# Prompt attention with one head per round instead of two, and score multiplications on the queries' own 64 rows

## The chip, the cores and the metric

The kernel runs on one core of one Trainium2 chip. The metric is the device time of one launch in microseconds (us): the median of three runs before the change was 2295.22 us (2295.04 to 2303.36). Of the five engines three matter here: TensorE (PE: multiplications and transposes, which write PSUM), VectorE (DVE) and ScalarE (ACT). Each works through its own instructions in the order in which the program lists them and waits at semaphores for the others. PSUM has eight banks per partition; a bank holds 512 float32 columns.

## The reference, cut to what matters

One layer of an encoder: projections, two kinds of attention, an output projection and an expert layer. The change touches the attention of the prompt, 512 tokens, in 4 blocks of 128 queries, with 8 heads of each kind:

```python
def stick_breaking_block(q, k, v, q_pos, k_pos):              # group A, heads of 64
    z = jnp.einsum('bqhd,bkhd->bhqk', q, k).astype(jnp.float32) * (SB_HEAD_DIM ** -0.5)
    valid = k_pos[None, :] < q_pos[:, None]
    log_keep = jnp.where(valid, jax.nn.log_sigmoid(-z), 0.0)
    tail = lax.cumsum(log_keep, axis=3, reverse=True) - log_keep
    a = jnp.where(valid, jnp.exp(jax.nn.log_sigmoid(z) + tail), 0.0)
    return jnp.einsum('bhqk,bkhd->bqhd', a.astype(v.dtype), v)

for i in range(T // Q_BLOCK):                                  # query block i sees keys 0 to (i + 1) * 128
    sb_parts.append(stick_breaking_block(sb_q[:, lo:hi], sb_k[:, :hi], sb_v[:, :hi], qp, kp))
    s = (jnp.einsum('bqhn,bkhn->bhqk', q_nope[:, lo:hi], k_nope[:, :hi])      # group B
         + jnp.einsum('bqhr,bkr->bhqk', q_rope[:, lo:hi], krope[:, :hi]))
    p = chunk_causal_softmax(s, qp, kp)
    mla_parts.append(jnp.einsum('bhqk,bkhv->bqhv', p.astype(v_mla.dtype), v_mla[:, :hi]))
```

The same stage also multiplies out the 32 remaining column blocks of the conditioning, `silu(c) @ w_ada`, because its weights can be streamed in meanwhile.

## The kernel before

The kernel is eight phases with a barrier of all engines between them. The change touches the end of one (`phase_latents`, which makes the latent projections) and one whole phase (`phase_prompt_attention`). In both all arithmetic is float32, and the trace shows each float32 product as two passes of TensorE; a transpose is one pass for each block of 128 x 128.

`phase_prompt_attention` runs 16 rounds, `ROUNDS` being 4 query blocks times 4 pairs of heads. A round of query block i works on W = 128(i+1) keys for two heads j = 0, 1, and each engine's order is written out by hand. In the order of the program TensorE does in each round:

- `transposes(r, pr, ...)` (L915): the softmax weights `pr` of both heads to PSUM banks 4 and 5
- `mla_scores(r + 1)` (L903, L905): the next round's group B scores with their mask, to banks 2 and 3
- `values(r, vm, pT, ...)` (L927): the copied transposes `pT` against the values, the two heads in the lower and the upper 64 partitions of bank 7
- `sb_scores(r + 1)` (L892, L894): the next round's group A scores, to banks 0 and 1
- `conditioning(r)` (L939): 16 products, 32 passes, on a 1 MB piece of `w_ada`
- `transposes(r, t2, ...)` (L915): the stick-breaking weights of both heads, again to banks 4 and 5
- `values(r, vt, aT, ...)` (L927): as above, to bank 6

Between a transpose and the `values` that use it, both banks must be copied to SBUF: ScalarE copies head 0's (L866), VectorE head 1's (L972). ScalarE's round is the exponential of the stick-breaking logits (L875), the softmax exponentials of the next round (L858), three activations for its softplus (L846, L848, L850), one output copy and the copies of transposes. VectorE's round is two scans (L1002), the logits (L1004), a row maximum (L963), the reciprocal and scaling of the softmax (L978, L981), the rest of softplus (L984) and copies.

The group A queries lie in `qT` with two heads stacked, head 2c in partitions 0 to 63 of column block c and head 2c+1 in 64 to 127, and `kT` likewise. To multiply one head alone, GpSimd makes two copies in `phase_latents`, `qz[0]` and `qz[1]` (L618, L624), each with the other head's 64 rows zero, so that the score product runs over all 128 rows.

Of the kernel before, what the change touches and what calls it, by code (L numbers as in the profile page):

```python
# [26 lines left out]
ALU = mybir.AluOpType  # L27
# [4 lines left out]
P = 128  # L32
# [513 lines left out]
def phase_latents(nc, A, env):  # L546
# [17 lines left out]
    qz = [sb(f"qz{j}", 46 + 8 * j, [P, SBW // P, SEQ]) for j in range(2)]  # L564
# [4 lines left out]
    env["env"].update(ckvT=ckvT, qmT=qmT, kmT=kmT, vm=vm, krT=krT, qabsT=qabsT, qz=qz)  # L569
# [4 lines left out]
    qz_ready = sem("qz_ready")  # L574
# [24 lines left out]
    with nc.Block() as block:  # L599
# [195 lines left out]
def phase_prompt_attention(nc, A, env):  # L795

    sb, sem, PS, C, ident = (env[k] for k in ("sb", "sem", "PS", "C", "ident"))
    stat, qz, kT, vt, qmT, kmT, vm = (env[k] for k in ("stat", "qz", "kT", "vt", "qmT", "kmT", "vm"))
# [8 lines left out]
    peak, total, inverse = stat[:, 3, 0:2], stat[:, 4, 0:2], stat[:, 5, 0:2]  # L807
# [7 lines left out]
             "mT_psum aT_psum mT0 mT1 aT0 aT1 om_psum os_psum om_out os_out").split()  # L815
# [4 lines left out]
    assert 2 * R == NREST  # L820

    def W(r):
        return (ROUNDS[r][0] + 1) * P

    with nc.Block() as block:
        @block.sync
        def _(sp):
            for r in range(R):
                if r >= 2:

                    sp.wait_ge(S["ada_psum"], r - 1)
                c0 = (2 * KD + 2 * r) * P
                sp.dma_start(wada[r % 2][:], A["w_ada"][0].rearrange("(k p) m -> p k m", p=P)[:, :, c0:c0 + 2 * P]).then_inc(wada_in[r % 2], 16)
# [6 lines left out]
        def _(act):  # L840
            def softplus(r):
                w = W(r)
                act.wait_ge(S["z_psum"], r + 1)
                if r:
                    act.wait_ge(S["tail"], 2 * r)
                act.activation(t1[:, :, 0:w], PS[:, 0:2, 0:w], ACT.Abs).then_inc(S["z_abs"], 1)  # L846
                act.wait_ge(S["z_abs"], r + 1)
                act.activation(t1[:, :, 0:w], t1[:, :, 0:w], ACT.Exp, scale=-1.0).then_inc(S["soft1"], 1)  # L848
                act.wait_ge(S["soft1"], r + 1)
                act.activation(t1[:, :, 0:w], t1[:, :, 0:w], ACT.Ln, bias=1.0).then_inc(S["soft2"], 1)  # L850

            def softmax(r):
                w = W(r)
                act.wait_ge(S["s_bias"], r + 1)
                if r:
                    act.wait_ge(S["mT_psum"], r)
                for j in range(2):
                    act.activation(pr[:, j, 0:w], PS[:, 2 + j, 0:w], ACT.Exp, bias=peak[:, j:j + 1], scale=MLA_SCALE,  # L858
                                   accum_out=total[:, j:j + 1]).then_inc(S["p_exp"], 1)

            def transposed(r, dst, psum, done, used):
                i = ROUNDS[r][0]
                act.wait_ge(S[psum], r + 1)
                if r:
                    act.wait_ge(S[used], r)
                act.activation(dst[:, 0, 0:i + 1, :], PS[:, 4, 0:W(r)].rearrange("p (k n) -> p k n", n=P), ACT.Copy).then_inc(S[done], 1)  # L866


            act.preload_act_table_set("natural_log_exp_and_others")
            softmax(0)  # L870
            softplus(0)
            transposed(0, pT, "mT_psum", "mT0", "om_psum")
            for r, (i, hp) in enumerate(ROUNDS):
                act.wait_ge(S["logit"], r + 1)
                act.activation(t2[:, :, 0:W(r)], t2[:, :, 0:W(r)], ACT.Exp).then_inc(S["a_ready"], 1)  # L875
                if r + 1 < R:
                    softmax(r + 1)
                    softplus(r + 1)
                act.wait_ge(S["om_psum"], r + 1)
                act.activation(omT[:, hp, i * P:(i + 1) * P], PS[:, 7, 0:P], ACT.Copy).then_inc(S["om_out"], 1)  # L880
                transposed(r, aT, "aT_psum", "aT0", "os_psum")
                if r + 1 < R:
                    transposed(r + 1, pT, "mT_psum", "mT0", "om_psum")

        @block.tensor
        def _(pe):
            def sb_scores(r):
                i, hp = ROUNDS[r]
                if r:
                    pe.wait_ge(S["logit"], r)  # L890
                for j in range(2):
# [5 lines left out]
            def mla_scores(r):  # L897
# [1454 lines left out]
```

## Time and profile before

| | us |
|---|---|
| median of 3 runs | 2295.22 |
| profiled execution | 2298.71 |
| its span, first to last instruction | 2296.9 |
| prompt attention, first score product to the last step on the conditioning | 267.66 to 446.62 |
| TensorE busy over the whole span | 2065.3 |
| VectorE, ScalarE, GpSimd busy | 1607.1, 820.0, 912.6 |

The profiled execution took 2298.71 us, 3.5 us more than the median; its span is 1.8 us shorter than its time. Prompt attention is 179 us of the span, 8%. In the profile a label such as `128*64` in a TensorE row gives rows and columns of the array that the weights take: `128*128` uses all of it, `64*128` 64 rows, `128*64` 64 columns. TensorE's times overlap by design: a pass starts before the one before it has ended, and the last pass of a group shows some 0.27 us although the next may start 0.11 us after it. Lengths of stages are therefore read from start to start.

### The profile page before, as it was taken

To read this page: it belongs to the slowest core of one execution; us is meant where nothing else is said; L and a number is where in the kernel's file an instruction comes from. 1 tells how busy PE (TensorE), PEld (TensorE's weight loads), DVE (VectorE), ACT (ScalarE), POOL (GpSimd) and SP (SyncE) were. 2 spreads that over 40 slices of the span, in tenths; PEclk is the share of its full clock that TensorE was granted. 3 is DMA by queue.
4 is the path that set the end of the run, shared out by engine and by line. 5 is a ranking of instruction groups with operands and counts; after the bars stand their busy time and mean duration, and the time that the engine had idled before them with its cause. 6 is when DMAs were issued, how large, how long until landed. Compare 5 with 4: busy or idle time off the path is not lost.

```text
span 2296.9 us, 35086 instructions
## 1 busy us (share of the span) xinstructions
PE 2065.3 (90%) x12507; PEld 1803.2 (79%) x12507; DVE 1607.1 (70%) x3202; ACT 820.0 (36%) x1542; POOL 912.6 (40%) x684
## 2 busy tenths in 40 slices
PE   6997899777799994577899999999999999999997
PEld 6895587655556994466799998998899899999996
DVE  2423256443324999997788888888888888888887
ACT  2313245333322111698233333333334333333333
POOL 0001000000000252200677766777677766777763
PEclk9998899999999997799999999999999999999998
DMA  8211132253250000335999999999999999999995
GB/s 276 88 44 54 49 117 92 89 169 121 96 222 1 2 1 1 156 146 219 349 368 357 371 350 367 353 373 357 356 369 360 367 347 372 354 373 362 361 367 188
DMA packets 193927, 537.68 MB, mean 234 GB/s; under 512 B 19845, under 2 KB 76458, under 8 KB 191658
## 3 DMA queue, kind: packets, MB, share of 16 engines
q1 hardware_dynamic: 119808, 267.53, 32.7%
q0 software_dynamic: 73728, 268.47, 30.6%
q8 instruction: 45, 0.74, 0.1%
q10 hardware_dynamic: 298, 0.55, 0.1%
q14 instruction: 48, 0.39, 0.1%
HBM read 505.35 MB, written 31.15 MB: 234 GB/s over the span
## 4 chain that ended last, share of the span: by engine, by line
PE 44%; DVE 6%; DMA 6%; issue 2%; DVEq 1%; SPq 0%; ACT 0%; POOL 0%; POOLq 0%
PE PS L2214 20%; PE PS L2226 19%; DMA u<-in_u_experts 5%; PE PS L2203 4%; DVE second L1968 2%; DVE first L1967 1%; DVE first L1963 1%; DVE rows L2263 1%; DMA gates<-stage 1%; DVE v_l L2304 0%; DVE vacc L2277 0%; PE PS L1984 0%; POOL rows L1878 0%; ACT uT_h L2138 0%; DVEq L1968 0%
## 5 line engine op out<-in xcount | busy, mean ns | idle before, releaser
L1878 POOL DMA_INDIRECT rows<-in_v_experts,eidx x256 | 424.2, 1657 | 76.8 <-issue 70.7
L2214 PE MATMUL PS<-h_hi,uT_h 128*128 128x384 f32 x1024 | 355.8, 347 | 0.0
L1878 POOL DMA_INDIRECT rows<-in_u_experts,eidx x256 | 272.8, 1066 | 206.7 <-POOLq L160 140.3
L2214 PE MATMUL PS<-h_hi,uT_l 128*128 128x384 f32 x1024 | 345.3, 337 | 0.0
L2214 PE MATMUL PS<-h_lo,uT_h 128*128 128x384 f32 x1024 | 344.4, 336 | 0.0
L2277 DVE SCALAR_TENSOR_TENSOR vacc<-rows,egate,vacc 128x1024 f32<-128x1024 f32 x254 | 329.5, 1297 | 2.2
L2253 DVE TENSOR_TENSOR uT_l<-PS,uT_h 128x512 fp32r<-128x512 f32 x256 | 177.1, 692 | 202.5 <-ACT uT_h L2138 202.5
L2263 DVE SCALAR_TENSOR_TENSOR rows<-rows,htok 128x1024 f32<-128x1024 f32 x256 | 312.4, 1225 | 0.0
L2226 PE MATMUL PS<-v_h,a_h 128*128 128x512 f32 x768 | 311.0, 405 | 0.0
L2226 PE MATMUL PS<-v_l,a_h 128*128 128x512 f32 x768 | 300.0, 391 | 0.0
L2138 ACT ACTIVATE uT_h<-PS 128x512 fp32r<-128x512 f32 x256 | 153.1, 598 | 362.3 <-PE PS L2203 362.1
L2226 PE MATMUL PS<-v_h,a_l 128*128 128x512 f32 x768 | 238.1, 391 | 0.0
L2131 POOL TENSOR_TENSOR gl<-gl,gt 128x384 f32<-128x384 f32 x128 | 134.8, 1053 | 221.6 <-ACT gl L2182 221.5
L2214 PEld LDWEIGHTS PS<-h_lo,uT_h 128*128 128x128 f32 x1024 | 194.2, 190 | 0.0
L2214 PEld LDWEIGHTS PS<-h_hi,uT_h 128*128 128x128 f32 x1024 | 194.0, 189 | 0.0
L2214 PEld LDWEIGHTS PS<-h_hi,uT_l 128*128 128x128 f32 x1024 | 193.6, 189 | 0.0
L2182 ACT ACTIVATE gl<-PS 128x384 f32<-128x384 f32 x128 | 62.9, 491 | 334.1 <-PE PS L2214 334.1
L1651 POOL TENSOR_TENSOR hot<-hot,topf 128x4096 bf16<-128x4096 bf16 x4 | 28.4, 7096 | 385.2 <-DVE hot L1826 385.2
L2203 PE MATMUL PS<-const,u 128*128 128x128 f32 x1024 | 156.3, 275 | 20.4 <-DMA u<-in_u_experts 8.9
L2226 PEld LDWEIGHTS PS<-v_h,a_l 128*128 128x128 f32 x768 | 144.2, 188 | 31.3
L2226 PEld LDWEIGHTS PS<-v_l,a_h 128*128 128x128 f32 x768 | 144.8, 189 | 25.8
L2226 PEld LDWEIGHTS PS<-v_h,a_h 128*128 128x128 f32 x768 | 144.4, 188 | 26.2
(355 smaller groups left out, 3575.5 us busy)
## 6 DMA issues: line engine op xcount, KB each, us to landing
u<-in_u_experts SPq DMA_DIRECT2D x128, 512.0 KB, 8.6
vraw<-in_v_experts SPq DMA_DIRECT2D x128, 512.0 KB, 6.1
gt<-gates SPq DMA_DIRECT2D x32, 768.0 KB, 9.6
gates<-stage SPq DMA_DIRECT2D x5, 4096.0 KB, 11.5
wada_b<-in_w_ada SPq DMA_DIRECT2D x16, 1024.0 KB, 5.2
wada<-in_w_ada SPq DMA_DIRECT2D x8, 1024.0 KB, 8.6
kc<-in_cache_sb_k SPq DMA_DIRECT2D x8, 1024.0 KB, 7.5
vc<-in_cache_sb_v SPq DMA_DIRECT2D x8, 1024.0 KB, 5.5
```

The lines of the kernel that those rows point to most:

```text
L1651: sync(pool.tensor_tensor(hot[:], hot[:], topf[t % 2][:].unsqueeze(3).broadcast_to((P, NQ, TOPK, TOPK)), ALU.mult))
L1878: pool.indirect_dma_start(out=rows[slot][:], out_offset=None, in_=A["u_experts" if kind == "u" else "v_experts"][0], in_offset=bass.Indire ...
L1968: dve.tensor_tensor(second[g][:], C["iota"].unsqueeze(1).broadcast_to((P, G, NKEYS)), sel[:, 1, bass.ds(token, G)].unsqueeze(2).broadcast_ ...
L2131: pool.tensor_tensor(act_by_block, act_by_block, gt[e][:, :, c, :], ALU.mult).then_inc(S["weighed"], 1)
L2138: act.activation(uT[q % 2][HI][:, 4 * b:4 * b + 4, :], PS[:, 0, :].rearrange("p (k n) -> p k n", k=4), ACT.Copy).then_inc(S["uT_hi"], 1)
L2182: act.activation(gl[q % 2][:], PS[:, 1, 0:DN], ACT.Gelu).then_inc(S["gelu"], 1)
L2203: mm = pe.transpose(PS[:, 0, j * P:(j + 1) * P], u[q % UR][:, k * P:(k + 1) * P], ident)
L2214: mm = pe.matmul(PS[:, 1, 0:DN], uT[q % 2][w][:, k, :], h[m][:, k, :], start=k == 0 and (w, m) == PASSES[0], stop=k == KD - 1 and (w, m) = ...
L2226: mm = pe.matmul(PS[:, 2 + 2 * t + b, :], a[q % 2][w][:, t * P:(t + 1) * P], v[q % 2][m][:, b * 512:(b + 1) * 512], start=fresh and (w, m) ...
L2253: dve.tensor_tensor(uT[q % 2][LO][:, 4 * b:4 * b + 4, :], PS[:, 0, :].rearrange("p (k n) -> p k n", k=4), uT[q % 2][HI][:, 4 * b:4 * b + 4 ...
L2263: dve.scalar_tensor_tensor(out=row[:], in0=row[:], scalar=1.0, in1=htok[:, t, :], op0=ALU.mult, op1=ALU.mult, accum_out=dots[:, t, j:j + 1 ...
L2277: dve.scalar_tensor_tensor(out=vacc[:, t, :], in0=row[:], scalar=egate[:, t, j:j + 1], in1=vacc[:, t, :], op0=ALU.mult, op1=ALU.add).then_ ...
```

## The change

A round is now one head (32 rounds, n, with j = n % 2), and every buffer that held two heads in one instruction is used half by half. Scores are issued two rounds ahead: `mla_scores(n + 2)` and `sb_scores(n + 2)` stand in round n, into the bank of the same j. The copies of transposes go by head: ScalarE copies `pT` and `aT` of the even rounds, VectorE those of the odd ones, each on a semaphore of its own (`pT_out[j]`, `aT_out[j]`). `conditioning(n)` does 8 products instead of 16. The output copies (L880, L990 before) are still one for each pair of heads. The zero-padded copies `qz` and GpSimd's work on them are gone: the score product takes the 64 rows of its head from `qT` and `kT`.

```diff
-    qz = [sb(f"qz{j}", 46 + 8 * j, [P, SBW // P, SEQ]) for j in range(2)]
...
             pool.memset(krpad[:, :, 0:HD], 0.0).then_inc(pad_zero, 1)
-            for j in range(2):
-                pool.memset(qz[j][:], 0.0).then_inc(qz_ready, 1)
-            pool.wait_ge(qz_ready, 2)
-            for j in range(2):
-                own = slice(j * HD, (j + 1) * HD)
-                if j:
-                    pool.wait_ge(qz_ready, 3)
-                pool.tensor_copy(qz[j][own], qT[own, :, 0:SEQ]).then_inc(qz_ready, 1)
...
-    ROUNDS = [(i, hp) for i in range(PT) for hp in range(H // 2)]
+    ROUNDS = [(i, h) for i in range(PT) for h in range(H)]
...
+            def softplus(n):
+                w, j = W(n), n % 2
+                act.wait_ge(S["z_psum"], n + 1)
+                if n >= 2:
+                    act.wait_ge(S["tail"], n - 1)
+                act.activation(t1[:, j, 0:w], PS[:, j, 0:w], ACT.Abs).then_inc(S["z_abs"], 1)
...
+            for n in range(2):
+                softmax(n)
+                softplus(n)
+            transposed(0, pT, "mT_psum", pT_out, "om_psum")
+            for n in range(R):
+                w, j = W(n), n % 2
+                act.wait_ge(S["logit"], n + 1)
+                act.activation(t2[:, j, 0:w], t2[:, j, 0:w], ACT.Exp).then_inc(S["a_ready"], 1)
+                if n + 2 < R:
+                    softmax(n + 2)
+                    softplus(n + 2)
+                if j:
+                    attended(n)
+                    if n + 1 < R:
+                        transposed(n + 1, pT, "mT_psum", pT_out, "om_psum")
+                else:
+                    transposed(n, aT, "aT_psum", aT_out, "os_psum")
...
-                for j in range(2):
-                    pe.matmul(PS[:, j, 0:W(r)], qz[j][:, hp, i * P:(i + 1) * P], kT[:, hp, 0:W(r)], start=True, stop=False)
-
-                    mm = pe.matmul(PS[:, j, i * P:(i + 1) * P], ident, C["drop"], start=False, stop=True)
-                mm.then_inc(S["z_psum"], 1)
+                own = slice(j * HD, (j + 1) * HD)
+                if n >= 2:
+                    pe.wait_ge(S["logit"], n - 1)
+                pe.matmul(PS[:, j, 0:W(n)], qT[own, h // 2, i * P:(i + 1) * P], kT[own, h // 2, 0:W(n)], start=True, stop=False)
+
+                pe.matmul(PS[:, j, i * P:(i + 1) * P], ident, C["drop"], start=False, stop=True).then_inc(S["z_psum"], 1)
...
+            for n in range(2):
+                sb_scores(n)
+                mla_scores(n)
+            for n in range(R):
+                transposes(n, pr, "p_ready", aT_out, n // 2, "mT_psum")
+                if n + 2 < R:
+                    mla_scores(n + 2)
+                values(n, vm, pT, pT_out, "om_out", 7, "om_psum")
+                if n + 2 < R:
+                    sb_scores(n + 2)
+                conditioning(n)
+                transposes(n, t2, "a_ready", pT_out, n // 2 + 1, "aT_psum")
+                values(n, vt, aT, aT_out, "os_out", 6, "os_psum")
...
+            start(0)
+            start(1)
             weights(0)
...
+            for n in range(R):
+                w, j = W(n), n % 2
+
+                dve.wait_ge(S["soft"], n + 1)
+                if n >= 2:
+                    dve.wait_ge(S["aT_psum"], n - 1)
                 last = w - 1
...
+                dve.tensor_tensor_scan(t2[:, j, last::-1], C["ones"][:, 0:1].broadcast_to((P, w)), t1[:, j, last::-1], 0.0, ALU.mult, ALU.add
+                                       ).then_inc(S["tail"], 1)
+                dve.wait_ge(S["tail"], n + 1)
+                dve.tensor_tensor(t2[:, j, 0:w], PS[:, j, 0:w], t2[:, j, 0:w], ALU.subtract).then_inc(S["logit"], 1)
+                if j:
+                    transposed(n, pT, "mT_psum", pT_out, "om_psum")
+                elif n:
+                    attended(n - 1)
+                if n + 2 < R:
+                    start(n + 2)
+                if n + 1 < R:
+                    weights(n + 1)
+                if j:
+                    transposed(n, aT, "aT_psum", aT_out, "os_psum")
             attended(R - 1)
```

How this stands in TensorE's queue is seen in the last query block, from the values of group B to those of group A. Before (`pT,vm` are group B's values, `kT,qz` the group A scores, `const` with no second name the mask, `cT,wada_b` the conditioning, `const,t` the transposes of the stick-breaking weights, `aT,vt` the values of group A, `const,pr` the next round's softmax weights):

```order
L927 MATMUL PS<-pT,vm 64x128 x8
L892 MATMUL PS<-kT,qz_1330 128x512
L894 MATMUL PS<-const 128x128
L892 MATMUL PS<-kT,qz_1331 128x512
L894 MATMUL PS<-const 128x128
L939 MATMUL PS<-cT,wada_b_1843 128x99 x16
L915 MATMUL PS<-const,t_1838 128x128 x8
L927 MATMUL PS<-aT,vt 64x128 x8
L915 MATMUL PS<-const,pr 128x128 x8
```

The same stretch of TensorE's queue after the change, for one of the two heads:

```order
L924 MATMUL PS<-pT,vm 64x128 x4
L894 MATMUL PS<-kT,qT 128x512
L896 MATMUL PS<-const 128x128
L935 MATMUL PS<-cT,wada_b_1834 128x99 x8
L914 MATMUL PS<-const,t_1830 128x128 x4
L924 MATMUL PS<-aT,vt 64x128 x4
L914 MATMUL PS<-const,pr 128x128 x4
```

What was one pass through this list for two heads is now two passes with half of each group. Nothing stands between the transposes of `t` and the values that need their copies, before as after.

ScalarE in the last query block before, one round (`t` first is the exponential of the logits, `pr,stat` the softmax, the three rows behind it softplus, `omT` an output copy, `aT` and `pT` copies of transposes):

```order
L875 ACTIVATE t_1838<-t_1838 128x1024
L858 ACTIVATE pr,stat<-PS,stat 128x512 x2
L846 ACTIVATE t_1837<-PS 128x1024
L848 ACTIVATE t_1837<-t_1837 128x1024
L850 ACTIVATE t_1837<-t_1837 128x1024
L880 ACTIVATE omT<-PS 128x128
L866 ACTIVATE aT<-PS 128x512
L866 ACTIVATE pT<-PS 128x512
```

ScalarE there after the change, from the softmax of an even round to the end of the odd one behind it:

```order
L853 ACTIVATE pr,stat<-PS,stat 128x512
L842 ACTIVATE t_1829<-PS 128x512
L844 ACTIVATE t_1829<-t_1829 128x512
L846 ACTIVATE t_1829<-t_1829 128x512
L860 ACTIVATE aT<-PS 128x512
L875 ACTIVATE t_1830<-t_1830 128x512
L853 ACTIVATE pr,stat<-PS,stat 128x512
L842 ACTIVATE t_1829<-PS 128x512
L844 ACTIVATE t_1829<-t_1829 128x512
L846 ACTIVATE t_1829<-t_1829 128x512
L865 ACTIVATE omT<-PS 128x128
L860 ACTIVATE pT<-PS 128x512
```

The copy of `aT` stands right behind a softplus, as it did, but only in every second round; in the others VectorE makes it.

## Rows read from the trace of the kernel before

**Rows 1.** Busy time by stretch: start:end, length, busy of each engine, PEclk, DMA.
```profile
262.00:264.00 2.00, 2.00 (x11) 2.00 (x11) 0.69 (x1) 0.00 (x0) 0.00 (x0) 0.50 0.00 0
300.00:330.00 30.00, 28.45 (x230) 25.32 (x229) 16.74 (x41) 14.68 (x39) 0.00 (x0) 1.00 0.42 139
```
**Rows 2.** TensorE's waits from 284 to 434 us: total, times, longest.
```profile
PE PS L927 <- ACT aT L866: 9.0, 14, 0.9
PE PS L927 <- DVE aT L972: 0.5, 1, 0.5
```
**Rows 3.** Timeline of TensorE, a round of query block 3: start us, length us.
```profile
406.53 1.09 PE L915 MATMUL PS<-const,pr 128*128 128x128 f32 x8
...
409.72 1.58 PE L927 MATMUL PS<-pT,vm 128*64 128x128 f32 x16
411.23 1.13 PE L892 MATMUL PS<-kT,qz 128*128 128x512 f32 x2
...
413.49 3.71 PE L939 MATMUL PS<-cT,wada_b 128*128 128x99 f32 x32
417.04 1.04 PE L915 MATMUL PS<-const,t 128*128 128x128 f32 x8
418.91 1.55 PE L927 MATMUL PS<-aT,vt 128*64 128x128 f32 x16 [0.83 <-ACT aT L866]
420.39 1.09 PE L915 MATMUL PS<-const,pr 128*128 128x128 f32 x8
```
**Rows 4.** Timeline of TensorE, a round of query block 0.
```profile
292.43 0.39 PE L903 MATMUL PS<-kmT,qmT 96*128 96x128 f32 x2
...
293.42 0.44 PE L927 MATMUL PS<-pT,vm 128*64 128x128 f32 x4
293.79 0.49 PE L892 MATMUL PS<-kT,qz 128*128 128x128 f32 x2
...
294.78 3.71 PE L939 MATMUL PS<-cT,wada_b 128*128 128x99 f32 x32
298.33 0.38 PE L915 MATMUL PS<-const,t 128*128 128x128 f32 x2
299.14 0.44 PE L927 MATMUL PS<-aT,vt 128*64 128x128 f32 x4 [0.43 <-ACT aT L866]
```
**Rows 5.** Timeline of TensorE, parts of query blocks 1 and 2.
```profile
324.37 0.60 PE L915 MATMUL PS<-const,t 128*128 128x128 f32 x4
325.53 0.66 PE L927 MATMUL PS<-aT,vt 128*64 128x128 f32 x8 [0.56 <-ACT aT L866]
326.12 0.66 PE L915 MATMUL PS<-const,pr 128*128 128x128 f32 x4
...
377.53 0.82 PE L915 MATMUL PS<-const,t 128*128 128x128 f32 x6
379.04 1.12 PE L927 MATMUL PS<-aT,vt 128*64 128x128 f32 x12 [0.70 <-ACT aT L866]
380.09 0.87 PE L915 MATMUL PS<-const,pr 128*128 128x128 f32 x6
```
**Rows 6.** Timeline of TensorE, start of the first round and of the second.
```profile
267.66 0.77 PE L892 MATMUL PS<-kT,qz 128*128 128x128 f32 x2 [1.65 <-PEq L160]
...
284.80 0.44 PE L915 MATMUL PS<-const,pr 128*128 128x128 f32 x2
```
**Rows 7.** Groups of ScalarE's instructions in the next phase: busy us, mean ns.
```profile
L1186 ACT ACTIVATE st<-st 128x528 f32<-128x528 f32 x8 | 5.1, 642 | 0.3
```
**Rows 8.** Timeline of GpSimd in the latent phase.
```profile
190.74 3.83 POOL L624 COPY qz<-qT 64x2048 f32<-64x2048 f32 x2
```
**Rows 9.** Timeline of VectorE in the same stretch.
```profile
192.79 1.82 DVE L740 TENSOR_SCALAR stat<-stat 128x5 f32<-128x5 f32 x1 [6.95 <-ACT junk L632]
194.51 0.16 DVE L741 TENSOR_SCALAR stat<-stat 128x5 f32<-128x5 f32 x1
```

More of the change, by code:

```diff
@@ L806, in phase_prompt_attention @@
     pT = sb("pT", 14, [P, 2, PT, P])
-    peak, total, inverse = stat[:, 3, 0:2], stat[:, 4, 0:2], stat[:, 5, 0:2]
+    peak, total, inverse = ([stat[:, row, j:j + 1] for j in range(2)] for row in (3, 4, 5))
     wada = [sb(f"wada_b{i}", (66, 123.5)[i], [P, KD, 2 * P]) for i in range(2)]
@@ L827, in _ @@
         def _(sp):
-            for r in range(R):
+            for r in range(R // 2):
                 if r >= 2:
-                    sp.wait_ge(S["ada_psum"], r - 1)
+                    sp.wait_ge(S["ada_psum"], 2 * (r - 1))
                 c0 = (2 * KD + 2 * r) * P
@@ L840, in _ @@
         def _(act):
[L841 to L850, printed above, removed]
@@ L869, in _ @@
-            act.preload_act_table_set("natural_log_exp_and_others")
[L870 to L883, printed above, removed]
+            def softplus(n):
[4 more added lines that the diff above has]
+                act.activation(t1[:, j, 0:w], PS[:, j, 0:w], ACT.Abs).then_inc(S["z_abs"], 1)
+                act.wait_ge(S["z_abs"], n + 1)
+                act.activation(t1[:, j, 0:w], t1[:, j, 0:w], ACT.Exp, scale=-1.0).then_inc(S["soft1"], 1)
+                act.wait_ge(S["soft1"], n + 1)
+                act.activation(t1[:, j, 0:w], t1[:, j, 0:w], ACT.Ln, bias=1.0).then_inc(S["soft2"], 1)
@@ new lines, in mla_scores, with transposes @@
+            def mla_scores(n):
+                i, h = ROUNDS[n]
+                j = h % 2
+                if n >= 2:
+                    pe.wait_ge(S["p_exp"], n - 1)
+                pe.matmul(PS[:, 2 + j, 0:W(n)], qmT[:, h, i * P:(i + 1) * P], kmT[:, h, 0:W(n)], start=True, stop=False)
+                pe.matmul(PS[:, 2 + j, i * P:(i + 1) * P], C["chunk_row"][0:QK, :], C["chunk_col"][0:QK, :], start=False, stop=True
+                          ).then_inc(S["s_psum"], 1)
+            def transposes(n, src, need, freed, count, done):
+                j = n % 2
+                pe.wait_ge(S[need], n + 1)
+                if count:
+                    pe.wait_ge(freed[j], count)
+                for k in range(ROUNDS[n][0] + 1):
+                    mm = pe.transpose(PS[:, 4 + j, k * P:(k + 1) * P], src[:, j, k * P:(k + 1) * P], ident)
+                mm.then_inc(S[done], 1)
@@ L929, in values, with conditioning @@
+            def values(n, v, wT, turned, free, bank, done):
+                i, h = ROUNDS[n]
+                j = h % 2
+                pe.wait_ge(turned[j], n // 2 + 1)
+                if n >= 2:
+                    pe.wait_ge(S[free], n // 2)
+                for k in range(i + 1):
+                    mm = pe.matmul(PS[j * HD:(j + 1) * HD, bank, 0:P], v[:, k, h * HD:(h + 1) * HD], wT[:, j, k, :],
+                                   start=k == 0, stop=k == i)
                 mm.then_inc(S[done], 1)
-            def conditioning(r):
+            def conditioning(n):
+                r, j = divmod(n, 2)
@@ L945, in _ @@
[L945 to L954 removed]
+                for k in range(KD):
+                    mm = pe.matmul(PS[:, 6, P + n * NC_:P + (n + COPIES) * NC_], wada[r % 2][:, k, j * P:(j + 1) * P],
+                                   cT[:, k, :].unsqueeze(1).broadcast_to((P, COPIES, NC_)), start=k == 0, stop=k == KD - 1)
@@ L974, in weights @@
-            def weights(r):
-                w = W(r)
-                start(r)
-                dve.wait_ge(S["p_exp"], 2 * (r + 1))
-                dve.reciprocal(inverse, total).then_inc(S["p_inv"], 1)
-                dve.wait_ge(S["p_inv"], r + 1)
-                for j in range(2):
-                    dve.tensor_scalar(pr[:, j, 0:w], pr[:, j, 0:w], inverse[:, j:j + 1], None, ALU.mult).then_inc(S["p_ready"], 1)
-                dve.wait_ge(S["soft2"], r + 1)
-                dve.scalar_tensor_tensor(out=t1[:, :, 0:w], in0=PS[:, 0:2, 0:w], scalar=0.0, in1=t1[:, :, 0:w],
-                                         op0=ALU.max, op1=ALU.add).then_inc(S["soft"], 1)
```

156 lines of the change are left out of this document (52 added, 104 removed).

## The prediction

> **What bounds the stage now.** I first read the busy time by stretch [rows 1]: from 300 to 330 us TensorE is busy 28.45 of 30, VectorE 16.74, ScalarE 14.68, and TensorE's granted clock is 1.00, the 2.4 GHz level. Then the list of waits [rows 2]: over the 150 us in which the rounds run evenly TensorE waits 15 times, 9.5 us in all, every time for a copy of the transposed stick-breaking weights. It never waits for a score, a softmax or a scan. So the stage is bound by TensorE's own queue plus one short wait per round; scores two rounds ahead can only remove waits that the list doesn't have. What the change is worth is therefore what it does to the length of TensorE's queue and to that one wait.
>
> The timelines give the pieces, read from start to start. In query block 3 [rows 3] a round lasts 420.39 - 406.53 = 13.86 us. A lone pass costs 0.11: the 32 of conditioning take 298.33 - 294.78 = 3.55 [rows 4].
>
> **The change, term by term**, per old round (two new rounds), for query blocks 0, 1, 2, 3 in this order.
>
> *Values, one head at a time.* Each head's values use 64 of the array's columns. In block 3 two heads' 16 passes take 411.23 - 409.72 = 1.51 and 420.39 - 418.91 = 1.48, less than 16 x 0.11 = 1.76: the second head's passes begin beside the first's. In blocks 0, 1 and 2 the pair takes 0.37 [rows 4], 326.12 - 325.53 = 0.59 and 380.09 - 379.04 = 1.05 [rows 5]. Alone a head pays its passes in full and a change of shape behind them, which I price at 0.10: in block 0 the group B scores take 293.42 - 292.43 = 0.99 and the group A scores 294.78 - 293.79 = 0.99, where 8 passes are 0.89, and each of these stretches holds one change between the values' 64 columns and wider tiles. Two heads alone: 2 x (2, 4, 6, 8 passes x 0.11 + 0.10) = 0.64, 1.08, 1.52, 1.96. The loss is 0.27, 0.49, 0.47, 0.46, and there are two such stages: +0.54, +0.98, +0.94, +0.93. Bounds: 0, should the overlap survive with other passes between the heads, and 0.10 more per stage.
>
> *Changes of shape.* Each of the two score stretches holds one per old round, then two: +0.20 everywhere. Bounds 0 and 0.40.
>
> *The second wait.* Transposes to values lasts 0.81 [rows 4], 1.16, 1.51 [rows 5], 1.87 [rows 3]. With one head the transposes are half (2, 4, 6, 8 passes become 1, 2, 3, 4), the copy of a bank and its two signals stay: 0.70, 0.94, 1.18, 1.43. But it comes twice: 1.40, 1.88, 2.36, 2.86. That is +0.59, +0.72, +0.85, +0.99. Behind the waiting values stand the next round's transposes and all else that TensorE does; nothing in its queue can go ahead. Below: 0, if something filled the second wait; above, see the first rival.
>
> *The 64-row scores.* The trace has no change from 64 rows to 128 without a wait in it. The nearest rows are the changes from 64 columns, 0.10, and those from 96 rows: in block 0, 8 score passes of 96 rows and their two neighbours fit the 0.99 without a second loss. The new program has one such change per head, from score to mask. I take 0.10, as for the other half-array shape: +0.20. Bounds 0 and 0.40. The pass itself I leave at its price; the two score stretches of block 0, one of 96 rows and one of 128, both take 0.99, so rows are not what a pass is paid by.
> The Trainium skill, page TensorEngine Tiling (Array Packing), Key Properties, says that a change of tiling mode, as against a change of tile, drains TensorE. By it the score's 64 rows are a mode of their own, the 0.20 is due; by the 96-row rows it would be 0, and the total below would be 3 us less.
>
> *What hides.* VectorE and ScalarE get twice the instructions at half the width. ScalarE's copy for an even head stands behind softplus for two rounds on, three instructions of some 0.64 at 528 columns [rows 7], 1.93, which starts when the score is out; TensorE meanwhile does 16 passes of conditioning and four transposes, 16 x 0.11 + 0.44 = 2.2. So the copy is just not late in block 3, and well in time in block 0, where softplus is shorter and conditioning is not. VectorE has 13 us of slack in 30. The `w_ada` pieces are as many and as large, and each buffer is freed after its second half: SyncE's queue does not change.
>
> *GpSimd's padding.* It runs in the phase before and looks hidden, since nobody waits for it by name. But VectorE's L740 on 5 numbers takes 1.82 us, its twin L741 0.16 [rows 9], and it ends with GpSimd's copies at 190.74 + 3.83 = 194.57 [rows 8]. Everything that follows in that phase comes after it. Without the copies: 1.82 - 0.16 = 1.66 back. Bounds 0 and -1.7.
>
> *First round and end.* The first round lasts 284.80 - 267.66 = 17.1 us [rows 6], because its chain of softmax and scan is not yet covered. One head's chain is shorter, and the losses above come in it too. I take 0; bounds -3 and +2, twice the loss in an even round of block 0 to either side. The last round I count like its neighbours.
>
> **The sum.** Block 0: 0.54 + 0.20 + 0.59 + 0.20 = 1.53 for 3 rounds; block 1: 2.10, block 2: 2.19, block 3: 2.32, for 4 each: 4.6 + 8.4 + 8.8 + 9.3 = 31.1. Less 1.7 for GpSimd: +29.4. The profiled execution took 2298.71, so 2328.1; it lies 3.5 above the median of the runs shown, and against the median it is 2295.2 + 29.4 = 2324.6.
>
> **Rivals.**
>
> *The copies are late.* The 0.3 us between 2.2 and 1.93 is thin, and the softmax exponential stands ahead of softplus. If each even head of blocks 1 to 3 (24 of them) waits 0.3 to 0.6 longer, the time is 2332 to 2339. For it: the margin. Against it: half of ScalarE's time is idle now.
>
> *The clock drops.* From 262 to 264 us, just ahead of this stage, TensorE is busy without a break in 64-row passes, and the granted clock stays at 0.50, the 1.2 GHz level [rows 1]. If the new score passes and twice as many waits let it fall for a sixth of the stage (30 us), the passes in it, some 13 us at full clock for every 15, take twice as long: about 13 more, 2338. Against it: the clock is 1.00 now with a wait in every round, and the 64-row passes are a tenth of the queue.
>
> *Not slower, by overlap.* If single heads' 64-wide passes ran beside their neighbours as the two heads' values do now, no loss would be left: a pass beside another costs 0.055. Per head of block i that saves 2 x 2(i+1) values passes and two score passes of (i+1) x 0.11 at half price, 0.33(i+1); 8 heads x 10 x 0.33 = 26 us, and 2324.6 - 26 = 2298, the same as before; with the changes of shape gone too (0.4 x 15 = 6), 2292. It decides from 18 us on, where the loss falls under 0.5%. Against it: in the rows only passes that stand directly behind each other overlap, and in the new queue transposes or 128-row masks stand between.
> The Trainium skill, TensorE: Matmul & The Clock Gate, Part 3 (packing small matmuls), says that multiplications on different row or column groups of the array run at the same time. The two heads' values agree with it, at 1.51 for 1.76; no row shows it across a full-width pass.
>
> *The waits go.* If finer steps freed TensorE of both waits per pair, 2 x (0.49 + 0.62 + 0.75 + 0.89) x 4 = 22 us would go (a stretch less its passes and the change of shape), and it would be 2303, within 0.5%. Against it: the order has nothing to put between transposes and values.
>
> **Chances and range.** The forecast (with its terms inside their bounds) 0.66, for 2314 to 2333; copies late 0.13; clock 0.10; overlap 0.06, split over the sign; waits gone 0.05. One run of this kernel can't be told from another within 0.5%, 11.5 us, that is 2283.7 to 2306.7. Slower by more: 0.66 + 0.13 + 0.10 = 0.89, and a little of the last two: 0.90. Same 0.08, faster 0.02. The range of 8 in 10: 2308, where the values lose nothing and the shapes half, to 2339, where the copies are late or the clock drops a little.
>
> **What would show it.** In the profile after: TensorE waits for `aT` some 31 times instead of 15, 0.4 to 0.9 each, about 20 us in all; the stage lasts some 210 us instead of 179; eight values passes of one head take 0.95 to 1.0 in block 3 and a round 8.0 to 8.2; VectorE's L740 takes under 0.3. Wrong: values stretches near 0.75 per head (overlap), TensorE waiting for scores or softmax (another bound), a clock under 1.00 after 300 us, or a mask that starts as close behind a 64-row score as behind a 128-row one.

## The result and the profile after

| | before | after |
|---|---|---|
| median, us | 2296.9 (2295.04 to 2303.36, 4 runs) | 2330.41 (2329.05 to 2333.02, 4 runs) |
| profiled execution, its span | 2298.71, 2296.9 | 2329.05, 2327.2 |
| prompt attention | 267.66 to 446.62: 178.96 | 262.35 to 474.87: 212.52 |
| round of two heads, query blocks 0 to 3 | 7.36, 9.21, 11.56, 13.86 | 9.17, 11.55, 13.96, 16.36 |

After to before is 1.0142 (95% interval 1.0119 to 1.0165): slower by 33.5 us between the medians and by 30.3 between the profiled spans. The prediction was 2324.6, with 2308 to 2339 as its range; the direction and the range held. Against the profiled execution it was 2328.1, where 2329.05 was measured.

TensorE's waits after, from 280 to 480 us, where the rounds run evenly (total, times, longest):

```profile
PE PS L924 <- DVE aT L966: 8.9, 15, 0.8
PE PS L924 <- ACT aT L860: 8.1, 15, 0.7
PE PS L924 <- DVE pT L966: 0.8, 1, 0.8
PE PS L924 <- ACT pT L860: 0.7, 1, 0.7
```

[Rows 2] had 15 waits, 9.5 us. Now there are 32, 18.5 us, again all for copied transposes and none for a score, a softmax or a scan; the two for `pT` stand in the last two rounds, where no scores are left to come between, and the window of [rows 2] ends before that place. Scores two rounds ahead took away no wait.

The same stretch as in [rows 1] (length; busy of PE, PEld, DVE, ACT, POOL; PEclk; DMA share, GB/s):

```profile
300.00:330.00 30.00, 27.35 (x189) 21.72 (x187) 14.13 (x44) 13.85 (x41) 0.00 (x0) 1.00 0.26 84
```

TensorE is still the bound, at the 2.4 GHz level, but gets 189 passes into the 30 us instead of 230, and 84 GB/s of weights are streamed beside them instead of 139: the same work, passed through more slowly.

TensorE after, one head of query block 3 (start us, length us), to be held against [rows 3]:

```profile
442.97 1.09 PE L924 MATMUL PS<-aT,vt 128*64 128x128 f32 x8 [0.78 <-DVE aT L966]
443.99 0.66 PE L914 MATMUL PS<-const,pr 128*128 128x128 f32 x4
444.49 1.02 PE L903 MATMUL PS<-kmT,qmT 96*128 96x512 f32 x2
445.35 0.38 PE L905 MATMUL PS<-const 96*128 96x128 f32 x2
445.66 1.09 PE L924 MATMUL PS<-pT,vm 128*64 128x128 f32 x8
446.68 1.12 PE L894 MATMUL PS<-kT,qT 64*128 64x512 f32 x2
447.73 0.49 PE L896 MATMUL PS<-const 128*128 128x128 f32 x2
448.06 1.93 PE L935 MATMUL PS<-cT,wada_b 128*128 128x99 f32 x16
449.82 0.60 PE L914 MATMUL PS<-const,t 128*128 128x128 f32 x4
451.11 1.09 PE L924 MATMUL PS<-aT,vt 128*64 128x128 f32 x8 [0.69 <-ACT aT L860]
```

From start to start: eight values passes take 446.68 - 445.66 = 1.02, so two heads 2.04 where the pair took 1.51. The score with its mask takes 448.06 - 446.68 = 1.38, two 2.76, where the padded pair took 2.26.

Query block 0, with [rows 4]:

```profile
293.68 0.43 PE L924 MATMUL PS<-pT,vm 128*64 128x128 f32 x2
294.04 0.49 PE L894 MATMUL PS<-kT,qT 64*128 64x128 f32 x2
294.46 0.49 PE L896 MATMUL PS<-const 128*128 128x128 f32 x2
294.78 1.93 PE L935 MATMUL PS<-cT,wada_b 128*128 128x99 f32 x16
296.54 0.27 PE L914 MATMUL PS<-const,t 128*128 128x128 f32 x1
297.20 0.43 PE L924 MATMUL PS<-aT,vt 128*64 128x128 f32 x2 [0.38 <-DVE aT L966]
```

Here one head's score and mask, four passes, take 0.74; four lone passes at 0.11 would be 0.44. In block 3 it is 1.38 for 2 x 4 + 2 passes of 128 columns, 1.10. The excess, 0.28 to 0.30, hardly depends on the width: it is paid per change, not per column.

VectorE's first small step in the latent phase (the phase before prompt attention), with [rows 9], and in a fence of its own two groups of TensorE's products there, the last of them with the first score behind it:

```profile
192.48 0.17 DVE L730 TENSOR_SCALAR stat<-stat 128x5 f32<-128x5 f32 x1 [6.94 <-ACT junk L622]
```
```profile
231.98 13.95 PE L706 MATMUL PS<-ckvT,wuk 128*64 128x512 f32 x32
256.74 3.96 PE L723 MATMUL PS<-qmT,wukT 64*128 64x128 f32 x32 [0.93 <-issue]
262.35 0.46 PE L894 MATMUL PS<-kT,qT 64*128 64x128 f32 x2 [1.65 <-PEq L160]
```

The same two groups before the change:

```profile
233.45 15.64 PE L716 MATMUL PS<-ckvT,wuk 128*64 128x512 f32 x32
259.91 6.09 PE L733 MATMUL PS<-qmT,wukT 64*128 64x128 f32 x32 [0.93 <-issue]
```

The small step takes 0.17 instead of 1.82, as predicted. But the stage starts 5.3 us earlier, not 1.7. Of the 1.65 only 1.2 are left where the first group begins (45.4 instead of 46.6 us into the phase). The rest is the clock, in two places. Before, the granted clock stood at 0.50 from 233.8 to 237.2, right at the start of the first group (15.64 us), and fell to 0.50 again at 261.1, in the midst of the last 32 products [rows 1] (6.09 us). After, both groups ran at the 2.4 GHz level (13.95 and 3.96 us); the clock fell at 263.5, behind them. That is 1.2 + 1.7 + 2.1 = 5.0 within the phase.

**Where the 30.3 us come from**, profile to profile: the latent phase starts 0.30 earlier and is 80.81 - 75.80 = 5.01 shorter, the stage is 33.56 longer, and behind the stage another 2.09 are lost. -0.30 - 5.01 + 33.56 + 2.09 = 30.34. Of the 2.09 some 1.5 are lost in the first 70 us of the next phase, where the stretches at half clock lie otherwise (the first lasts 13.7 us instead of 10.2); which of them costs what was not taken apart.

### The profile page after: what moved, and what is told of

Its sections match the earlier page's. It is cut to its first block, busy times and chain, and to the rows that moved or that the text cites. A ratio compares the mean times of both kernels' runs of the same rounds, so it can differ in the third digit from the quotient of the medians.

```text
span 2327.2 us, 35299 instructions
## 1 busy us (share of the span) xinstructions
PE 2088.6 (90%) x12507; PEld 1808.7 (78%) x12507; DVE 1617.1 (69%) x3282; ACT 831.4 (36%) x1606; POOL 905.5 (39%) x680
## 4 chain that ended last, share of the span: by engine, by line
PE 45%; DVE 6%; DMA 4%; issue 2%; DVEq 1%; SPq 0%; POOL 0%; ACT 0%; POOLq 0%
PE PS L2211 20%; PE PS L2223 20%; PE PS L2200 4%; DMA u<-in_u_experts 4%; DVE second L1965 2%; DVE first L1964 1%; DVE first L1960 1%; DMA gates<-stage 0%; PE PS L1981 0%; DVE rows L2260 0%; DVE v_l L2301 0%; DVE vacc L2274 0%; POOL rows L1875 0%; DVEq L1965 0%; DVE yo L2287 0%
```

## The experiments

Their stage times and rounds come from one profiled execution each; its time lies above the median in e2, e5, e8 and e10 (2316.68 for 2308.59 in e2), so a stage isn't to be set against a median. Away from a block's first and last round the rounds repeat within 0.02 us wherever the clock is 1.00, so they are what tells the theories apart. Each ratio is to runs of the kernel before that were made beside it, with medians of 2296.08 to 2298.29. "Round" is always two heads, blocks 0 to 3. The phase before is called the latent phase; its length is from ScalarE's first square to the first score product.

| | median, us | ratio to before (95%) | stage | round |
|---|---|---|---|---|
| e1 padded | 2325.44 | 1.0127 (1.0088 to 1.0167) | 210.79 | 8.79, 11.17, 13.57, 15.97 |
| e2 conditioning between | 2308.59 | 1.0050 (1.0033 to 1.0066) | 200.30 | 8.28, 10.42, 12.63, 15.11 |
| e3 rows only | 2300.47 | 1.0012 (0.9992 to 1.0032) | 188.00 | 7.93, 9.79, 12.16, 14.44 |
| e4 heads alternate | 2291.35 | 0.9961 (0.9940 to 0.9981) | 173.77 | 7.36, 9.20, 11.06, 12.92 |
| e5 = e1 + e2 | 2305.99 | 1.0033 (1.0016 to 1.0050) | 191.10 | 7.90, 10.03, 12.24, 14.72 |
| e6 = e7 + e4 | 2285.16 | 0.9945 (0.9927 to 0.9962) | 170.10 | 7.33, 8.97, 10.62, 12.28 |
| e7 adjacent | 2285.73 | 0.9953 (0.9940 to 0.9967) | 171.81 | 7.33, 8.98, 11.12, 13.21 |
| e8 before, conditioning between | 2288.71 | 0.9964 (0.9951 to 0.9976) | 171.24 | 6.86, 8.57, 10.83, 13.81 |
| e9 copies first | 2274.40 | 0.9911 (0.9895 to 0.9926) | 159.88 | 6.81, 8.31, 9.82, 11.97 |
| e10 padding later | 2301.80 | 1.0022 (1.0004 to 1.0040) | 178.74 | as before |

### e1: the changed kernel with 128-row scores

```diff
-pe.matmul(PS[:, j, 0:W(n)], qT[own, h // 2, i * P:(i + 1) * P], kT[own, h // 2, 0:W(n)], start=True, stop=False)
+pe.matmul(PS[:, j, 0:W(n)], qz[j][:, h // 2, i * P:(i + 1) * P], kT[:, h // 2, 0:W(n)], start=True, stop=False)
```

and GpSimd's padding as before.

> The changed kernel with the group A scores again on zero-padded queries, 128 rows; GpSimd's padding is back in the phase before, all else as after the change. Theory (the change from a 64-row pass to the 128-row mask costs TensorE 0.2 us per head, 32 times): the stage falls from 212.6 us by 6.2 to about 206.3, the mask starts 0.43 us after the second score pass in block 3 instead of 0.52, VectorE's first step in the latent phase takes 1.8 us again; in all about 2326 us. Rival (the 64-row passes are free and the whole loss lies in single heads' values and the second wait): the stage stays at 212.6, in all 2330 to 2334.

```profile
447.89 1.13 PE L903 MATMUL PS<-kT,qz 128*128 128x512 f32 x2
448.85 0.38 PE L905 MATMUL PS<-const 128*128 128x128 f32 x2
449.07 1.93 PE L944 MATMUL PS<-cT,wada_b 128*128 128x99 f32 x16
```

This is TensorE in block 3. Score and mask take 449.07 - 447.89 = 1.18 instead of 1.38: the mask starts 0.96 behind the score instead of 1.05, and conditioning 0.22 behind the mask instead of 0.33. Each round is 0.38 shorter than after, in every block. So one change from 64 rows to 128 costs 0.19 here, twice the 0.10 that the prediction took, 0.385 per round. The waits are as after. Over 15 rounds the rows are 5.8 us of the loss, not its main part. The stage gains only 1.7, to 210.8 where 206.3 was expected, since its first two rounds ran at the 1.2 GHz level until 287.4 us. The latent phase, with the padding and the 1.82 us step back, takes 78.3 instead of 75.8.

### e2: the changed kernel, conditioning moved into the wait

```diff
-                conditioning(n)
                 transposes(n, t2, "a_ready", pT_out, n // 2 + 1, "aT_psum")
+                conditioning(n)
                 values(n, vt, aT, aT_out, "os_out", 6, "os_psum")
```

> The changed kernel with the 16 passes of conditioning moved from ahead of the stick-breaking transposes to between them and the values that wait for their copy; nothing else. Theory (TensorE is the bound, the 17 us of waits for aT are nothing but the copy's time with an empty queue): these waits go, the stage falls to about 194 to 196 us, in all about 2313. Rival (the copies come late, or the transposes now wait for ScalarE's exponential, which conditioning had hidden): the waits move to another place in TensorE's queue, the stage stays above 207, in all above 2325.

TensorE's waits from 284 to 455 us:

```profile
PE PS L924 <- ACT aT L860: 1.2, 4, 0.3
PE PS L924 <- ACT pT L860: 0.7, 1, 0.7
```

The second wait is real and can be covered: 17 us of waits for `aT` become 1.2, rounds are 0.89, 1.13, 1.33 and 1.25 shorter. The stage is 12.2 us shorter, 200.3 where 194 to 196 was expected, and would be some 5 more: its first rounds again ran at half clock, until 289.5. Even so the kernel is slower than before, by what one head at a time costs in values, rows and changes of shape.

### e5: e1 and e2 together

> The changed kernel with both: padded queries on 128 rows, and conditioning between the transposes and the values of group A. What is left against the kernel before is then single heads' values and the changes of shape. Theory (the terms add up): a pair of heads takes 7.9, 10.0, 12.2 and 14.7 us in blocks 0 to 3, against 7.36, 9.21, 11.56, 13.86 before: 0.4 less than with 64 rows; the stage about 190 to 196 us, in all 2300 to 2310. Rival (without the waits the bound is ScalarE or VectorE, and TensorE's queue no longer counts): a pair takes as long as with 64 rows, 8.3, 10.4, 12.6, 15.1.

The two gains add: rounds of 7.90, 10.03, 12.24 and 14.72 are those of e2 less 0.38. Against e8 (below), which has conditioning in the same place but two heads in a round, they are 1.04, 1.46 and 1.41 longer in blocks 0 to 2. The values' 0.71, 1.14 and 1.09 and 0.25 for changes of shape, both measured in the changed kernel, make 0.96, 1.39 and 1.34: the parts account for the whole to 0.08. In block 3 it is 0.91 for 1.33, since there e8 still waits 0.77 per pair for a copy of `aT` and e5 only 0.29. That scores two rounds ahead are what shortens it is likely but not shown: no run has them with two heads in a round.

### e3: the kernel before with 64-row scores

```diff
-pe.matmul(PS[:, j, 0:W(r)], qz[j][:, hp, i * P:(i + 1) * P], kT[:, hp, 0:W(r)], start=True, stop=False)
+own = slice(j * HD, (j + 1) * HD)
+pe.matmul(PS[:, j, 0:W(r)], qT[own, hp, i * P:(i + 1) * P], kT[own, hp, 0:W(r)], start=True, stop=False)
```

and no padding; score, mask, score, mask as before.

> The kernel before, two heads per round, with only the scores changed: 64 rows of the queries and keys instead of the padded copies, in the same order (score, mask, score, mask), and no padding by GpSimd. Theory (each change of rows costs 0.1 to 0.2 us): 0.5 to 0.6 us per round, the stage 187 to 189 us instead of 179, less 1.7 to 5 us in the phase ahead; in all 2299 to 2304. Rival (64 rows are free): the stage stays 179 us, in all 2292 to 2295.

```profile
413.92 1.12 PE L883 MATMUL PS<-kT,qT 64*128 64x512 f32 x2
414.97 0.49 PE L884 MATMUL PS<-const 128*128 128x128 f32 x2
415.39 1.12 PE L883 MATMUL PS<-kT,qT 64*128 64x512 f32 x2
416.44 0.49 PE L884 MATMUL PS<-const 128*128 128x128 f32 x2
416.77 3.71 PE L929 MATMUL PS<-cT,wada_b 128*128 128x99 f32 x32
```

From the first score to the conditioning it takes 2.85 instead of 2.26 in block 3, and rounds are 0.57 to 0.60 longer in every block: three more changes (64 to 128, back, and 64 to 128) at 0.19. The stage loses 9.0, the latent phase gives 5.0 back, and the time is the same. In this order the padding just pays for itself, the clock in the latent phase included.

### e7: the kernel before, 64-row scores of two heads side by side

```diff
                 for j in range(2):
+                    own = slice(j * HD, (j + 1) * HD)
-                    pe.matmul(PS[:, j, 0:W(r)], qz[j][:, hp, i * P:(i + 1) * P], kT[:, hp, 0:W(r)], start=True, stop=False)
+                    pe.matmul(PS[:, j, 0:W(r)], qT[own, hp, i * P:(i + 1) * P], kT[own, hp, 0:W(r)], start=True, stop=False)
+                for j in range(2):
                     mm = pe.matmul(PS[:, j, i * P:(i + 1) * P], ident, C["drop"], start=False, stop=True)
```

> The kernel before, two heads per round, with 64-row scores of the two heads directly behind each other and both masks after them, no padding by GpSimd. Theory (passes on different halves of the rows run beside each other as those on different halves of the columns do): the score stretch of block 3 falls from 2.27 to about 1.6 us, a round takes 7.4, 9.0, 11.2, 13.2 us in blocks 0 to 3, the stage about 173 to 175, in all 2286 to 2291. Rival (row halves run one after the other, and only one change of rows is saved against score, mask, score, mask): rounds of 7.6, 9.5, 11.8, 14.1 us, the stage about 183, in all 2294 to 2300.

Block 3 falls from e3's 14.44 to 13.21, under before's 13.86; the score stretch takes 1.61 there, as in e6 (below), where e3's took 2.85. The two heads' products lie on different rows and run at once when they stand next to each other. This is what the change's 64 rows could have had with two heads in a round.

### e4: the kernel before, the two heads' values alternating

```diff
-                for j in range(2):
-                    h = 2 * hp + j
-                    for k in range(i + 1):
+                for k in range(i + 1):
+                    for j in range(2):
+                        h = 2 * hp + j
```

> The kernel before with one loop turned: in the values products the two heads alternate block by block (64 columns of the array each) instead of one head behind the other; nothing else. Theory (passes of two heads on different halves of the columns run beside each other when they stand next to each other, and giving that up is what single heads lose in the values): 16 passes take about 1.0 us instead of 1.5 in block 3, 12 take 0.8 instead of 1.05 in block 2, blocks 0 and 1 as now; the stage falls by 5 to 6 us to about 173.5, in all about 2291. Rival (the shorter stretch of two heads comes from the queue's looking ahead at the border of the heads alone, and there is one border either way or none): values as long as before or longer, in all 2296 to 2300.

```profile
406.87 1.09 PE L927 MATMUL PS<-pT,vm 128*64 128x128 f32 x16
407.90 1.12 PE L892 MATMUL PS<-kT,qz 128*128 128x512 f32 x2
```

Sixteen passes take 1.03, as long as eight of one head in the changed kernel (1.02), where before took 1.51. Block 3 gains 0.94, block 2 0.50, blocks 0 and 1 nothing. The overlap that the change gave up was not even whole before: the pair's values took 0.37, 0.59, 1.05 and 1.51 in blocks 0 to 3, against 0.72, 1.16, 1.60 and 2.04 for two heads apart in the changed kernel. So head after head saves some 0.55 from block 1 on however many passes there are, and alternating saves 1.01 in block 3.

### e6: e7 and e4 together

> Both at once on the kernel before: 64-row scores of the two heads directly behind each other, and the heads alternating in the values. Theory (both overlaps hold and add up): rounds of 7.4, 9.0, 10.7 and 12.3 us in blocks 0 to 3, the stage about 168 to 170, in all 2281 to 2286, faster than both kernels. Rival (with a shorter queue the chain softplus, VectorE, copy of the transposes sets the round): TensorE's waits for aT grow from 10 us to 15 or more and rounds of blocks 2 and 3 stay above 10.9 and 12.7.

TensorE in block 3: scores, masks, conditioning.

```profile
411.07 1.13 PE L883 MATMUL PS<-kT,qT 64*128 64x512 f32 x4
412.13 0.71 PE L885 MATMUL PS<-const 128*128 128x128 f32 x4
412.68 3.71 PE L930 MATMUL PS<-cT,wada_b 128*128 128x99 f32 x32
```

Two scores and two masks take 1.61, where before took 2.26 and the change 2 x 1.38. The rounds add up as they should, but the stage is only 1.7 shorter than e7's: in the last round the clock fell for 6.8 us, and that round, to the stage's end, took 15.13, where e7's took 12.37. The stretch with the fallen clock (columns as in the windows above):

```profile
423.00:429.80 6.80, 6.80 (x36) 6.49 (x33) 0.00 (x0) 0.28 (x1) 0.00 (x0) 0.50 0.00 0
```

### e8: the kernel before, conditioning moved into the wait

The edit of e2, in the kernel before.

> The kernel before, two heads per round and scores one round ahead, with conditioning moved between the stick-breaking transposes and the values that wait for their copy, as in the run where the changed kernel lost its waits. Theory (in this order the copies themselves stand behind the softplus that the new scores feed: ScalarE's behind three activations, VectorE's behind the last step, so they end 5.4 us after the scores whatever TensorE does meanwhile): the wait stays, rounds 7.0 to 7.4, 9.2, 11.6, 13.9 us, gain under 0.4 us per round and only in block 0 and 1, the stage 175 to 180, in all 2293 to 2299. Rival (the wait is the copy's own time, and issuing scores two rounds ahead has no part in its going): rounds fall by 0.45 to 0.9 to 6.9, 8.6, 10.8, 13.0, the stage about 168, in all about 2286.

My theory was that the wait needs scores two rounds ahead, because `aT`'s copies stand behind softplus. It fell in blocks 0 to 2: rounds are 0.50, 0.64 and 0.73 shorter and wait no more. It held, with 0.05, in block 3 and in the round just before it, where the scores of block 3 come in. There TensorE waits 0.77 for the values; VectorE's rows name the wait (its last softplus step, then its copy):

```profile
407.48 3.71 PE L939 MATMUL PS<-cT,wada_b 128*128 128x99 f32 x32
411.97 1.55 PE L927 MATMUL PS<-aT,vt 128*64 128x128 f32 x16 [0.77 <-issue]
```
```profile
410.04 1.23 DVE L984 SCALAR_TENSOR_TENSOR t<-PS,t 128x1024 f32<-128x1024 f32 x1 [3.08 <-ACT t L850]
411.18 0.68 DVE L972 COPY aT<-PS 128x512 f32<-128x512 f32 x1
```

The copy ends at 411.18 + 0.68 = 411.86, TensorE goes on at 411.97. Conditioning had ended at 411.19.

### e9: e6 with conditioning and copies in another order

```diff
-                conditioning(r)
+                conditioning(r, 0)
                 transposes(r, t2, "a_ready", r + 1, (("mT0", r + 1), ("mT1", r + 1)), "aT_psum")
+                conditioning(r, 1)
...
                 act.activation(t1[:, :, 0:w], t1[:, :, 0:w], ACT.Exp, scale=-1.0).then_inc(S["soft1"], 1)
+                if r:
+                    transposed(r - 1, aT, "aT_psum", "aT0", "os_psum")
...
+                if r:
+                    transposed(r - 1, aT, "aT_psum", "aT1", "os_psum")
                 dve.wait_ge(S["soft2"], r + 1)
```

The first part is 8 of conditioning's 32 passes, the second 24. ScalarE now copies `aT` ahead of softplus's logarithm, VectorE ahead of softplus's last step.

> The kernel with 64-row scores side by side and alternating heads in the values, and three moves more: the stick-breaking transposes stand after the first 8 of the 32 conditioning passes, ScalarE copies aT ahead of the logarithm, VectorE ahead of the last step of softplus. Theory (the copies then come out of the softplus chain and the remaining 24 passes cover them): TensorE no longer waits for aT, rounds of 6.9, 8.4, 10.0 and 11.6 us in blocks 0 to 3, the stage 158 to 162, in all 2272 to 2279. Rival (VectorE's chain of copy, softplus, scan and logits becomes the bound): TensorE waits for the logits ahead of the scores, rounds of blocks 2 and 3 stay above 10.4 and 12.0, the stage above 164.

TensorE's waits from 284 to 420 us, all, and a stretch of block 3:

```profile
PE PS L921 <- issue: 5.3, 5, 2.7
```
```profile
404.17 1.03 PE L933 MATMUL PS<-cT,wada_b 128*128 128x99 f32 x8
405.04 1.04 PE L909 MATMUL PS<-const,t 128*128 128x128 f32 x8
405.92 2.82 PE L933 MATMUL PS<-cT,wada_b 128*128 128x99 f32 x24
408.67 1.09 PE L921 MATMUL PS<-aT,vt 128*64 128x128 f32 x16
409.69 1.09 PE L909 MATMUL PS<-const,pr 128*128 128x128 f32 x8
```

The five waits that are left stand at the values of group B; in block 3 the second and third rounds wait 0.56 there and take 11.97, where 11.6 was expected. No wait for `aT` is left in any block. This is the fastest kernel of the study, 0.9% under before and 2.4% under the change, with two heads in a round and scores one round ahead. The wait for `aT` in block 3, which e8 kept, went without scores two rounds ahead, by the order of the copies and of the conditioning.

### e10: the kernel before, GpSimd's copies later

```diff
             pool.wait_ge(qz_ready, 2)
+            pool.wait_ge(up_ready, NT)
```

> The kernel before with GpSimd's copies of the padded queries waiting until VectorE has finished its first small step on the update; all else as before. Theory (the copies themselves hold VectorE's first step back): that step takes about 0.17 us instead of 1.82 and TensorE's first transposes come 1.65 us earlier, 8.4 instead of 10.05 after ScalarE's first square; the latent phase takes 79.2 us (that alone) down to 76 (if the clock also falls after the last latent products instead of in them); the prompt stage stays at 179.0; the time is 2292 to 2297 beside 2297. Rival (the step is slow for another reason, such as its first instruction on the engine): the step stays at 1.8, the latent phase at 80.8, the time at 2297.

VectorE, first in the place where the copies had been and then in the one where they now are; GpSimd's copies; TensorE behind them.

```profile
193.19 0.17 DVE L741 TENSOR_SCALAR stat<-stat 128x5 f32<-128x5 f32 x1 [6.95 <-ACT junk L633]
...
230.34 0.29 DVE L779 TENSOR_TENSOR rtmp<-qtok,const 128x128 f32<-128x128 f32 x1 [0.20 <-ACT qtok L655]
230.55 1.98 DVE L780 TENSOR_TENSOR rtmp<-qtok,const 128x128 f32<-128x128 f32 x1
232.45 0.28 DVE L781 TENSOR_TENSOR rtmp<-qtok,const 128x128 f32<-128x128 f32 x1
232.65 1.97 DVE L782 TENSOR_TENSOR rtmp<-qtok,const 128x128 f32<-128x128 f32 x1
```
```profile
230.45 4.03 POOL L625 COPY qz<-qT 64x2048 f32<-64x2048 f32 x2 [39.37 <-ACT qtok L655]
```
```profile
235.38 1.94 PE L700 MATMUL PS<-const,qtok 128*96 128x128 f32 x8 [5.97 <-DVEq L788]
```

The cause is shown: the first step is fast as soon as no copy runs beside it, TensorE's first transposes come 1.64 earlier in the phase, and the delay turns up where the copies went, once per copy. The time that I had put on it is wrong: the wait released later than I had meant, at 230 us, right beside four VectorE steps that TensorE waits for (5.97 instead of 2.58 before). The latent phase took 84.5, the kernel 2301.8.

## Why the prediction was right, term by term

Per round, blocks 0 to 3, measured from start to start of each group:

| term | predicted | measured | over 15 rounds |
|---|---|---|---|
| values, one head at a time | 0.54, 0.98, 0.94, 0.93 | 0.71, 1.14, 1.09, 1.08 | 15.4 for 13.0 |
| second wait | 0.59, 0.72, 0.85, 0.99 | 0.48, 0.59, 0.70, 0.80 | 9.8 for 12.0 |
| changes of shape | 0.20 | 0.25 | 3.8 for 3.0 |
| 64-row scores | 0.20 | 0.385 (e1) | 5.8 for 3.0 |

The stage came out at +33.6 for +31.1 (first round -0.3, predicted 0). The terms add up to 34.8 and the rounds to 33.8, in part because the last rounds of blocks 2 and 3 lose 2.22 and 2.15, less than the others there; the last has no next scores.

- **What bounds it** was right: TensorE's queue and one wait per head.
- **Values**: the mechanism was right, e4 shows it from the other side. The mis-sized part is what a lone head pays beyond its passes, taken as a change of shape of 0.10: a stretch of 1.02 less eight passes at 0.109 leaves 0.15, and as much in every block.
- **Second wait**: it came in every round, 0.4 to 0.8 each, 17.0 us for `aT` from 280 us on, where about 20 were predicted. The step that failed is that the copy and its signals would keep their time: a head's stretch less its transposes is 0.54 to 0.90, where the pair's was 0.59 to 0.99. The copies are not late; the even heads, ScalarE's, wait even less (8.1 us for 15) than the odd ones (8.9). So the rival of late copies falls. The rival that the waits go falls too: they went only where work was put between (e2).
- **64-row scores**: the choice of 0.10 was too low, its upper bound of 0.40 was what came. The Trainium skill, TensorEngine Tiling (Array Packing), Key Properties, says that a change of tiling mode drains TensorE. The traces agree in so far as such a change costs time: 0.19 for 64 rows to 128 (e1 and e3), 0.15 at the end of a lone head's 64-column passes; for 96 rows they show at most 0.06 (four transposes ahead of the 96-row scores take 444.49 - 443.99 = 0.50, where 4 x 0.109 is 0.44).
- **Overlap** as a rival falls: a head's eight passes take 1.02, not 0.75. It exists, but only between passes that stand close together in the queue (e4, e7).
- **GpSimd's padding**: 1.65 as predicted, and e10 shows the cause. But the latent phase gave 5.0, and the step that failed is that nothing else in it would move: 1.2 of the 1.65 arrived, and 1.7 and 2.1 came from two groups of products that had run partly at half clock. In five traces with the padding at its place (before, e1, e4, e5, e8) the phase takes 78.3 to 80.8, in six without it 75.8 to 76.4. That the clock is the rest is read from traces; no run moved it alone, and why it falls where it does stays open. It doesn't hang on the padding alone: in e1, with the padding back, the last 32 products began 72.7 us into the phase, close to before's 73.1, and took 3.96 all the same, since the clock fell only at 270.4.
- **Clock in the stage** as a rival falls for the change: 1.00 from 273.7 to 475.1. It did strike e1, e2 and e5 in their first rounds and e6 and e9 in their last, by some 2 to 5 us.

The total was better than its parts, and that is luck: from profile to profile the forecast was +29.4 and 30.3 came, but it had the stage 2.5 too short, the latent phase 3.3 too long and the end 2.1 too short; the last two the sum did not know. Within the stage, too, the values and rows (5.2 too small) were in part made up by the second wait (2.2 too large).

## What to carry to other kernels

Where one engine bounds a stage and its waits are for copies of its own results, more work ahead bought nothing by itself (at most it helped in block 3, once the conditioning stood in the wait, e5 against e8): first look in the list of waits for the one that the change is to remove. Half-array products gained here in pairs that stand side by side, and splitting a round by heads undoes just that while doubling each wait and each change of shape. A wait between two steps of one engine is covered by work that it has anyway, put between them, and by placing the other engines' copies ahead of long chains (e8, e9).

## What the runs showed of the hardware

- Passes on different halves of the array ran at once only where they stood close together: 16 values passes of two heads take 1.03 us alternating (e4), 1.51 head after head, 2.04 with other work between (after). What sets how close was not measured. Two 64-row scores with two masks take 1.61 side by side (e6), 2.85 in turn (e3).
- A change from a 64-row product to a 128-row one cost 0.19 us (e1, e3). A lone head's 64-column passes took 0.15 more than the passes alone (after). Ahead of 96-row products at most 0.06 was seen (after).
- A GpSimd copy of 64x2048 from SBUF to SBUF, 1.9 us, holds a VectorE step of 5 or 128 columns until it ends: 1.82 instead of 0.17, 1.98 and 1.97 instead of 0.28 (e10). The Trainium skill, SBUF — State Buffer, Who interferes with whom, says that GpSimd's ports are VectorE's second pair, and that where a VectorE instruction uses that pair, or reads two tensors in SBUF while GpSimd reads there too, the later of the two blocks until the other's instruction is through. The trace agrees, with the times just given; of the blocked steps the two of e10 read two tensors in SBUF.
- The same 32 products took 6.09 us (before) or 3.96 (after): the granted clock fell to 0.50 at 261.1, within them, or at 263.5, behind them. A saving of 1.65 us at the start of a phase stood beside a gain of 5.0 at its end; 3.8 of it were the clock's, and e1 shows that the clock can also spare these products with the padding in place.
